# Prompt attention of a decoder step: score blocks in pairs, with both masks behind both blocks

### What does this kernel compute?

```python
def _partial_rope(x, pos):               # rotates the first 16 of a head's 64 features
...
    out = jnp.concatenate([x1 * cos - x2 * sin, x2 * cos + x1 * sin, xf[..., ROT_DIM:]], axis=-1)
...
def _moba_core(q, k_sel, v_sel, sel_ok, k_own, v_own, own_ok):
...
    qs = q.astype(f32) * (hd ** -0.5)
    s_own = jnp.einsum("grqd,gkd->grqk", qs.reshape(KV_HEADS, GQA_REP, nq, hd), k_own.astype(f32)).reshape(h, nq, -1)
    s_own = jnp.where(own_ok[None], s_own, NEG_INF)
...
        p = jax.nn.softmax(jnp.concatenate([s_sel, s_own], axis=-1), axis=-1)
        out = jnp.einsum("hqk,hqkd->hqd", p[..., :n_sel], v_sel.astype(f32))
...
def _layer(x, pos, mem_k, mem_v, ssm_init, conv_buf, ffn_buf, attend, lw):
...
    z, xbc, dt_raw, q, k, v, qm, gates = _split_cols(xn @ lw["w_in"], IN_SPLITS)
...
    q = _partial_rope(q.reshape(b, l, ATT_HEADS, ATT_HEAD_DIM), pos)
    k = _partial_rope(k.reshape(b, l, KV_HEADS, ATT_HEAD_DIM), pos)
    v = v.reshape(b, l, KV_HEADS, ATT_HEAD_DIM)
    y_att = attend(q, k, v).reshape(b, l, ATT_WIDTH)
...
```

### Which lines change?

The two masks of a block leave `pe_scores_q` for a function of their own, and two blocks are taken together: scores i, scores i+1, mask i, mask i+1. Block 1's turns move from the end of a tile's iteration to the next one, behind the first half of the projection. Block 2's scores come behind the second half of the projection and block 3's directly behind them, ahead of the products of the tile before. VectorE and ScalarE are put in an order that answers to it: on VectorE the maxima of blocks 0 and 1 come together, the rotation follows the normalising of block 1, and the maxima of blocks 2 and 3 follow the rotation.

```diff
--- before.py
+++ after.py
@@ -1430,9 +1430,19 @@
                 for hh in range(2):
                     rows = slice(hh * 64, hh * 64 + 64)
                     pe.matmul(bank[:, hh, 0:w], a[rows, q, at], b[rows, j, 0:w], start=(n == 0), stop=False)
+
+        def pe_mask_q(pe, t, i):
+            at = slice(i * P, (i + 1) * P)
             for hh in range(2):
-                mm = pe.matmul(bank[:, hh, at], ident_r[:], causal_r[:], start=False, stop=True)
+                mm = pe.matmul(pair_bank(t, i)[:, hh, at], ident_r[:], causal_r[:], start=False, stop=True)
             mm.then_inc(s_full, 1)
+
+        def pe_two_blocks(pe, t, i):
+
+            pe_scores_q(pe, t, i)
+            pe_scores_q(pe, t, i + 1)
+            pe_mask_q(pe, t, i)
+            pe_mask_q(pe, t, i + 1)
 
         def pe_turns(pe, t, i):
             pe.wait_ge(p_norm, t * CH + i + 1)
@@ -1467,21 +1477,21 @@
                     pe_gate1(pe, 0, 1)
                 else:
                     pe_project(pe, t + 1, 0)
-                pe_scores_q(pe, t, 0)
+                if t:
+                    pe_turns(pe, t - 1, 1)
+                pe_two_blocks(pe, t, 0)
                 if t:
                     pe_turns(pe, t - 1, 2)
                 if not last:
                     pe_project(pe, t + 1, 1)
-                pe_scores_q(pe, t, 1)
                 if t:
                     pe_turns(pe, t - 1, 3)
-                pe_scores_q(pe, t, 2)
+                pe_two_blocks(pe, t, 2)
                 if t:
                     pe_products_q(pe, t - 1)
                 pe_turns(pe, t, 0)
-                pe_scores_q(pe, t, 3)
-                pe_turns(pe, t, 1)
             pe_own_scores(pe)
+            pe_turns(pe, KT - 1, 1)
             pe_turns(pe, KT - 1, 2)
             pe_gate1(pe, 0, 2)
             pe_turns(pe, KT - 1, 3)
@@ -1523,22 +1533,23 @@
             for t in range(KT):
                 last = t == KT - 1
                 if t:
-                    act_exp_q(act, t - 1, 3)
+                    act_turned(act, t - 1, 1)
+                act_exp_q(act, t, 0)
+                act_exp_q(act, t, 1)
+                if t:
                     act_turned(act, t - 1, 2)
-                act_exp_q(act, t, 0)
                 if not last:
                     act_raw(act, t + 1)
                 if t:
                     act_turned(act, t - 1, 3)
-                act_exp_q(act, t, 1)
                 act_exp_q(act, t, 2)
+                if not last:
+                    act_qhi(act, t + 1)
+                act_exp_q(act, t, 3)
                 if t:
                     act_y_q(act, t - 1)
                 act_turned(act, t, 0)
-                act_turned(act, t, 1)
-                if not last:
-                    act_qhi(act, t + 1)
-            act_exp_q(act, KT - 1, 3)
+            act_turned(act, KT - 1, 1)
             act_turned(act, KT - 1, 2)
             act_turned(act, KT - 1, 3)
             act_y_q(act, KT - 1)
@@ -1576,23 +1587,22 @@
             link = chains["dve"]
             for t in range(KT):
                 last = t == KT - 1
-                if t:
-                    dve_norm_q(dve, link, t - 1, 3)
                 dve_max_q(dve, t, 0)
+                dve_max_q(dve, t, 1)
                 dve_norm_q(dve, link, t, 0)
-                dve_max_q(dve, t, 1)
-                dve_max_q(dve, t, 2)
                 dve_norm_q(dve, link, t, 1)
                 if not last:
                     dve_rope_q(dve, link, t + 1)
+                dve_max_q(dve, t, 2)
                 dve_max_q(dve, t, 3)
+                if not last:
+                    dve_qlo(dve, t + 1)
+                dve_norm_q(dve, link, t, 2)
                 if t:
                     dve_y_q(dve, t - 1)
                 if not last:
-                    dve_qlo(dve, t + 1)
                     dve_sample_q(dve, t + 1)
-                dve_norm_q(dve, link, t, 2)
-            dve_norm_q(dve, link, KT - 1, 3)
+                dve_norm_q(dve, link, t, 3)
             dve_own(dve, link)
             dve_scores(dve, 0)
             dve_y_q(dve, KT - 1)
```

### Where does the old version spend its time?

One profiled execution on the slowest core, in us unless ns is written; L12 is line 12 of the kernel. 1 busy time (PEld: TensorE's weight loads), 2 busy tenths in 40 slices (PEclk: granted clock), 3 DMA queues, 4 the chain that ended last, 5 costly groups with the idle time before them and its releaser, 6 DMA issues.

```text
span 1740.8 us, 35266 instructions
## 1 busy us (share of the span) xinstructions
PE 1688.9 (97%) x13681; PEld 1560.7 (90%) x13681; DVE 1047.3 (60%) x1812; ACT 664.5 (38%) x1845; POOL 815.7 (47%) x921
## 2 busy tenths in 40 slices
PE   6999999999999999999999999999999999999997
PEld 6898889899888999786777998889999999999997
DVE  6787788732975324766664632222246997788564
ACT  4465546523564201555442112320125441443231
POOL 5554555565545566221554544236674134115235
PEclk9999999999999999999999999999999999999999
DMA  3313231323133223113986265532222222322323
GB/s 145 98 49 113 102 111 54 108 73 124 64 99 101 98 85 118 52 49 126 307 304 224 83 224 215 190 132 84 85 84 87 85 74 75 115 68 72 98 73 112
DMA packets 53612, 198.53 MB, mean 114 GB/s; under 512 B 6353, under 2 KB 7378, under 8 KB 49874
## 3 DMA queue, kind: packets, MB, share of 16 engines
q1 hardware_dynamic: 41762, 134.32, 23.4%
q10 hardware_dynamic: 7056, 46.85, 7.2%
q0 software_dynamic: 4640, 15.21, 2.7%
HBM read 180.43 MB, written 15.92 MB: 113 GB/s over the span
## 4 chain that ended last, share of the span: by engine, by line
PE 82%; DVE 10%; ACT 4%; issue 2%; DMA 1%; POOL 0%; DVEq 0%; POOLq 0%; ACTq 0%
PE dps L213 29%; PE dps L218 15%; PE dps L233 14%; PE dps L2583 3%; PE psLE L1724 2%; DVE cout L943 2%; PE dps L2587 2%; PE psY L1455 1%; PE psY L593 1%; PE psY L1747 1%; PE psLE L643 1%; PE psY L610 1%; PE psLE L2140 1%; PE psLE L2178 1%; PE psA L1733 1%
## 5 line engine op out<-in xcount | busy, mean ns | idle before, releaser
L3030 POOL TENSOR_TENSOR w_lo<-w_raw,w_hi 128x256 fp32r<-128x256 f32 x592 | 494.4, 865 | 12.4
L3026 POOL TENSOR_SCALAR w_hi<-w_raw 128x1024 fp32r<-128x1024 f32 x148 | 164.2, 1109 | 559.5 <-PE dps L233 274.4
L213 PE MATMUL dps<-xn_hi,w_hi 128*128 128x288 f32 x1504 | 325.1, 298 | 0.2 <-ACT fin L2817 0.2
L213 PE MATMUL dps<-xn_lo,w_hi 128*128 128x288 f32 x1504 | 320.0, 294 | 0.0
L213 PEld LDWEIGHTS dps<-xn_hi,w_hi 128*128 128x128 f32 x1504 | 242.0, 188 | 2.2 <-issue 0.8
L213 PEld LDWEIGHTS dps<-xn_lo,w_hi 128*128 128x128 f32 x1504 | 243.4, 189 | 0.0
L218 PE MATMUL dps<-xn_hi,w_lo 128*128 128x288 f32 x1504 | 215.4, 296 | 0.0
L218 PEld LDWEIGHTS dps<-xn_hi,w_lo 128*128 128x128 f32 x1504 | 205.5, 189 | 0.0
L233 PE MATMUL dps<-xn_hi,w_hi 128*128 128x288 f32 x624 | 142.7, 310 | 4.3 <-DVE xn_lo L375 3.4
L233 PE MATMUL dps<-xn_hi,w_lo 128*128 128x288 f32 x624 | 134.1, 296 | 0.0
L233 PE MATMUL dps<-xn_lo,w_hi 128*128 128x288 f32 x624 | 133.4, 295 | 0.0
(11 more groups left out here) (464 smaller groups left out, 3287.9 us busy)
## 6 DMA issues: line engine op xcount, KB each, us to landing
w_raw<-wstream_dram SPq DMA_DIRECT2D x209, 512.0 KB, 3.5
pages<-kv_pages_dram SPq DMA_DIRECT2D x70, 256.0 KB, 4.3
pages<-kv_pages_dram POOLq DMA_DIRECT2D x58, 256.0 KB, 3.8
st_in<-state_t_dram ACTq DMA_DIRECT2D x8, 1024.0 KB, 5.4
ssm_s_dram<-st_in ACTq DMA_DIRECT2D x8, 1024.0 KB, 4.2
kc<-mem_kt_dram ACTq DMA_DIRECT2D x4, 2048.0 KB, 9.6
vc<-mem_v_dram ACTq DMA_DIRECT2D x3, 2048.0 KB, 8.7
w_more<-wstream_dram SPq DMA_DIRECT2D x8, 512.0 KB, 4.3
```

What stands on the lines that cost most here:

```text
L213: pe.matmul(dps[:, par, b, 0:cw], w_hi[:, par, k * P:(k + 1) * P], a[:, k, c0:c0 + cw], start=(k == 0 and j == 0), stop=False)
L3026: pool.tensor_scalar(w_hi[:, par, :], w_raw[:, par, :], 1.0, 1.0, ALU.mult, ALU.mult).then_inc(w_hi_done, 1)
L3030: ins = pool.tensor_tensor(w_lo[:, par, at], w_raw[:, par, at], w_hi[:, par, at].bitcast(F32), ALU.subtract)
```

### How fast was the old version?

| what | value |
|---|---|
| time, median of 3 runs | 1741.49 us (1740.19 to 1745.49) |
| the profiled execution, its own time | 1742.83 us |
| its span | 1740.8 us |
| TensorE (PE) busy | 1688.9 us, 97% of the span |
| VectorE (DVE), ScalarE (ACT), GpSimd (POOL) busy | 1047.3, 664.5, 815.7 us |
| the chain that ended last | PE 82%, DVE 10%, ACT 4% |
| the prompt's attention | about 692 to 817 us |
| POOL's split in one turn of the loop | `w_hi` 742.49 to 743.53, `w_lo` 743.62 to 746.41 us |
| DVE's rotation in that turn | 746.82 to 749.86 us |

### What was predicted before the run?

It took raw copy, rotation, block 2's maximum and exp to bound the query-tile loop. Turns 5.3 + 1.4, first tile 3.1 and end 1.7 made 11.5 us, taken as 10.5: predicted 1752 us, range 1744 to 1757.

### Faster or slower?

Slower: a run takes 0.99% more time than it did.

| | before | after |
|---|---|---|
| time, median of 6 runs | 1741.01 us (1740.19 to 1745.49) | 1760.58 us (1757.21 to 1765.51) |
| ratio to before | | 1.0099, 95% interval 1.0082 to 1.0116 |
| profiled execution, its own time | 1742.83 us | 1757.21 us |
| span | 1740.8 us | 1755.2 us |
| mean granted TensorE clock | 0.996 | 0.992 |

What follows compares the result with a forecast made beforehand.

Steps and rivals of the forecast that it cites:

- The chain raw copy, rotation, maximum, exp: Query-tile loop: the next projection waits for block 2's exp, starting 7.45 us after the last one's end; TensorE's work fills 5.6.
- the rounded terms 0.8 + 4.4 + 1.0 + 1.3: From a projection's end: raw copy 0.8 us, rotation beside the split 4.4, block 2's maximum 1.0, its exp 1.3.
- The price of the overlap: Query rotation beside GpSimd's weight split: 4.37 us instead of 3.1, taken from the key rotation in the old trace.
- The sum: Query stage: five turns 5.3 us, rotation's last turn 1.4, first tile 3.1, end 1.7; together 11.5 us longer.
- The last term: End of the stage: 1.7 us longer, as the last tile's turns wait for a later low half of the outputs.
- this deduction: Whole kernel: 10.5 us taken instead of 11.5, since the stages behind may absorb some.
- one chain: Query-tile loop: raw copy, rotation, block 2's maximum and exp make TensorE wait 1.85 us; a turn becomes 16.5 us.
- The rival that it priced: Query-tile loop: exp ready when TensorE arrives, a turn 14.7 us, the kernel 1736 us; faster was given 0.08.
- Its saving per pair: TensorE in a turn: two of four changes between 64-row scores and 128-row work saved, about 0.3 us each.

### Why the prediction missed its size, though not its direction

**The cause.** The change made the kernel 1.0% slower (1760.58 against 1741.01 us), since on VectorE it put the rotation of the next query tile ahead of block 2's maximum (blocks are counted from 0), and at a time when GpSimd was splitting a weight tile. The next projection overwrites block 2's bank and so waits for its exp; TensorE stood 1.87 us in each turn, and a turn took 16.66 us instead of 15.45. The rotation began 0.9 us behind the end of a projection (748.36 against 747.47) and lasted 4.39 us, until 752.75; block 2's maximum followed at 752.79, its exp at 753.78, the projection at 755.07. Two runs show the cause in the loop. With only the split held back until the rotation was done, the multiply passes fell from 1.17 to 0.76 us, the wait to 0.53 us, the turn to 15.31 us and the time to 1746.7 us, not distinguishable from before. With TensorE's order left as changed, but block 2's maximum ahead of the rotation on VectorE, and the copies of the products and of block 0's turns ahead of block 3's exp on ScalarE, the turn was 14.53 us and the time 1744.4 us beside 1745.1 for the kernel before. So nothing that the change did to TensorE costs time in the loop. At both ends of the stage it is otherwise: the first tile lost 5.1 us and the last tile with the end 2.9 us of the stage's 16.6.

**What held.** The chain raw copy, rotation, maximum, exp was forecast at 7.45 us from a projection's end to the start of the next one (the rounded terms 0.8 + 4.4 + 1.0 + 1.3 add to 7.5), and measured 755.07 - 747.47 = 7.60. TensorE's wait was forecast at 1.85 us and measured 1.87; the turn at 16.5, measured 16.66 to 16.71. The price of the overlap came from the one place in the old trace where a rotation had run beside a split, the second key tile's, 4.37 us instead of 3.04; the new rotations took 4.39 (748.36 to 752.75). The Trainium skill, page "SBUF — State Buffer", section "Who interferes with whom", says that a VectorE instruction with two SBUF inputs contends with a GpSimd instruction that reads SBUF and one with at most one such input, outside certain modes, does not. The traces agree: the passes with two SBUF inputs went from 0.76 to 1.17 us and GpSimd's four pieces of `w_lo` from 2.8 to 4.34 us together, while block 1's maximum, whose input is in PSUM, took 0.69 us beside the split before the change and 0.68 without it after.

**The step that failed: no term for the clock.** The sum priced TensorE's waits by their length alone. Behind three of them, of 6.20, 1.87 and 2.17 us, the granted clock was low, and what followed ran in part at 1.2 GHz: a projection of 3.44 us took 4.81 in the first tile and 4.97 in the sixth turn, and the last tile's score pair 3.44 us instead of 2.02. That is 4.3 us of the 16.6 that the stage lost. With the first tile's wait and the loop's waits filled by repeated transposes the two projections took 3.44 us, and the stage was 2.5 us shorter at unchanged turns. The Trainium skill, page "TensorE: Matmul & The Clock Gate", section "What's actually happening", says that the throttled state is the default and that activity releases it; by that rule the filled waits keep the clock, and the trace agrees (granted clock 1.00 over both projections, 0.68 and 0.66 without the fill). In the whole time this gain was not resolved (1760.1 against 1760.6 us).

**The other terms.** The three parts of the stage, forecast and measured, the measured one also without the clock: first tile 3.1, measured 5.1 (3.7); six turns 6.7, measured 8.6 (7.1); last tile and end 1.7, measured 2.9 (1.5). Without the clock that makes 12.3 us beside a forecast of 11.5. In the first tile TensorE waited 6.2 us for block 2's exp, where two waits of 1.0 and 0.9 us had stood before. The last term had about the right size for a reason that the trace does not bear out, which is luck. The forecast put it down to a later low half of the outputs; that half was ready at 823.72, and the last tile's turns of block 2, which need it, began at 824.78, right behind a ScalarE copy that ended at 824.68, after a wait of 0.73 us where the kernel before had 1.23. The longest wait at the end, 2.17 us, is another:

```profile
814.21 0.51 ACT L1526 ACTIVATE prob_t<-psY 128x384 f32<-128x384 f32 x1
...
814.82 0.63 PE L1455 MATMUL psA<-cst,prob 128*128 128x128 f32 x4 [2.17 <-DVE prob L1579]
```

These turns of block 3 of the tile before follow the copy of block 2's turns, done at 814.72, and not the normalising that the row names: block 3's ended at 811.05. The copy now stands behind the last tile's first two exps, and the last tile has no second half of a projection to cover it.

**A deduction with no ground.** One microsecond was taken off since the stages behind might absorb some. They took 921.8 us behind the stage, and 921.7 before. So the 6.1 us between the 10.5 forecast and the 16.6 measured in the stage are 4.3 of clock, 0.8 of the terms and 1.0 of this deduction. Summing what the rows gave, 11.5, and leaving the clock out, would have said 1753; with the clock 1757 to 1758. That is the profiled execution, 1757.2 us. The median, 1760.6, lies 3 us above it, at a clock of 0.989 to 0.991 instead of 0.992; where these executions lost more is not known, as none of them was profiled.

**What the prediction did not see.** It named one chain. With block 2's maximum alone moved back ahead of the rotation, the turn was still 16.23 us and the time 1755.7, though the rotation now ran behind the split and took 3.04 us, as a second chain was only 0.4 us shorter: rotation, block 3's maximum, its exp, ScalarE's copy of block 0's turns, block 1's turns. The rival that it priced, 14.7 us a turn with no wait, is what TensorE's new order takes: 14.53 once both chains were out of the way. The whole time that it gave with it, 1736 us, did not come: it was 1744.4. Its saving per pair was close too: 0.64 us a turn measured between masks in pairs and masks behind their own blocks, against the 0.6 that it gave for two pairs. The Trainium skill, page "TensorEngine Tiling (Array Packing)", section "Key Properties", says that changing the tiling mode drains TensorE; the pairs take away four of eight changes between 64-row scores and 128-row work in a turn, so the trace agrees, at about 0.16 us each if all of the saving is theirs.

**What stays open.** Even the turn of 14.53 us brings no time in the whole, since the end of the stage is 1.7 to 4.9 us longer in every kernel with the new order of turns. The traces put much of that down to the wait ahead of the turns of block 3 of the tile before, 1.5 to 2.95 us in all seven, and the low clock behind it; but no run moved ScalarE's copy that it follows, so this is not tested. And the executions of one kernel differ by 5 to 11 us, which hides effects of 3 us such as the clock's.

### What carries over to other kernels?

When an order is changed to make one engine's work denser, follow each wait of that engine back through the in-order engines to what now stands ahead of it, and take away every chain within half a microsecond of the longest: mending one alone here gave 0.4 us a turn, both gave 2.1. Ask also what other engine works beside an instruction at its new place; a slower instance of the same instruction elsewhere in the old trace gives the price. Where TensorE is nearly always busy, a new wait can cost more than its length: here the work behind three waits took 1.4 to 1.5 us longer each at a low clock. And look at the first and the last pass of a loop by themselves: what covers a wait inside it can be missing there.

### What did the runs show of the hardware?

- The contention is mutual and sizable: with both engines on SBUF, VectorE's passes took 1.17 to 1.28 us instead of 0.76, and GpSimd's four pieces 4.34 instead of 2.8. It moved to what ran beside the split when the split was moved: 1.20 us instead of 0.69 for the queries' low half. In the first tile the normalising of block 1, with one SBUF input, took 1.51 us beside the split, and 0.62 us in a later tile without it, so one SBUF input alone did not keep an instruction clear of the split.
- A wait of 1.87 us in a turn of 16.7 was followed by a low clock in one turn of six, and in three of six with a wait of 1.5 us in a turn of 16.2; the other turns of the same shape ran at the full clock (one profile of each kernel).
- With 14 repeated transposes of 128x128 ahead of each projection the waits fell from 1.87 to 1.92 us to 0.39 us or less, and the granted clock stayed at 1.00 through all six turns.
